# The third half chunk behind each set of scores: its remainder on GpSimd instead of VectorE

## The edit

In each phase one half chunk, the one at the phase's scores plus 3 (15, 21, 28, 33, 39 and 45), has its remainder computed by GpSimd, with the same subtraction on the same buffers. VectorE skips those six. GpSimd does the first two ahead of its work on the queries and keys of branch A and the other four behind it. TensorE waits for these six on a signal of their own, and counts them out of VectorE's.

```diff
+        by_pool = [start + 3 for start in at_scores]
...
+        def wait_rest(pe, i):
+            if i in by_pool:
+                wait(pe, self.pool_rest, by_pool.index(i) + 1)
+            else:
+                wait(pe, self.rest, i + 1 - sum(x <= i for x in by_pool))
...
-                    wait(pe, self.rest, i + 1)
+                    wait_rest(pe, i)
...
-                    wait(dve, self.rounded, i + 1)
-                    hi, lo = split[i % 3]
-                    dve.tensor_tensor(lo, source(i), hi.bitcast(F32), ALU.subtract).then_inc(*self.rest.up())
+                    if i not in by_pool:
+                        wait(dve, self.rounded, i + 1)
+                        hi, lo = split[i % 3]
+                        dve.tensor_tensor(lo, source(i), hi.bitcast(F32), ALU.subtract).then_inc(*self.rest.up())
...
+            def rest_half(i):
+                wait(pool, self.rounded, i + 1)
+                hi, lo = split[i % 3]
+                pool.tensor_tensor(lo, source(i), hi.bitcast(F32), ALU.subtract).then_inc(*self.pool_rest.up())
...
             pool.wait_ge(self.ge.sem, self.ge.count)
+            rest_half(by_pool[0])
+            rest_half(by_pool[1])
             wait(pool, self.inverted, 1)
...
             pool.tensor_tensor(v, v, w, ALU.add).then_inc(*self.keys_normed.up())
+            for i in by_pool[2:]:
+                rest_half(i)
```

More of the change, by code:

```diff
@@ L253, in __init__ @@
         self.hid_split = signal("hidden_split")
-        self.bias_flipped = signal("bias_flipped")
+        self.bias_flipped = signal("bias_flipped_or_rest_by_pool")
+        self.pool_rest = self.bias_flipped
         self.bias_saved = signal("bias_saved")
@@ L903, in mixer @@
                                      self.parts_high, self.parts_low, self.qk_turned, self.qk_saved, self.scored, self.maxed,
-                                     self.expd, self.probs_turned, self.probs_saved, self.attended, self.saved,
+                                     self.expd, self.probs_turned, self.probs_saved, self.attended, self.saved, self.pool_rest,
                                      self.keys_normed, self.squared, self.mean_ready, self.rooted, self.inverted, self.values_normed, self.lam_ready, self.sunk,
```

## The computation

```python
h = rmsnorm(x, norm_mix[l])
qa, ka, va, qb_, kb, vb, qc, kc, vc, gate_logits = jnp.split(h @ w_in[l], split_points, axis=-1)
y_a = mixer_a(...)          # softmax(q k) v for each of the three kinds of attention
y_b = mixer_b(...)
y_c = mixer_c(...)
ys = jnp.stack([y_a, y_b, y_c], axis=2)
branches = jnp.einsum('bsnw,nwd->bsnd', ys, w_branch[l])
gates = jax.nn.sigmoid(gate_logits.reshape(b, s, N_BRANCH, D_MODEL))
merged = jnp.sum(gates * branches, axis=2)
...                         # merged @ w_out[l], added to x
```

## The kernel as it stood

| What | Value |
|---|---|
| Median of the timed runs | 3236.44 us |
| Profiled execution, span | 3231.7 us |
| TensorE busy, matmuls | 2839.8 us (88%) |
| VectorE busy | 1155.2 us (36%) |
| ScalarE busy | 988.5 us (31%) |
| GpSimd busy | 173.0 us (5%) |
| Subtractions of the mixers (L1282) | 128 of 128x1024, 160.0 us in all, 1256 ns each |
| Mean granted TensorE clock | 0.948 |

### Profiler output for the unedited kernel

How to read it: one execution, slowest core, us unless ns; L and a number is a source line. 1 busy time by engine, 2 the same in 40 slices (tenths; PEclk the granted TensorE clock), 3 DMA queues, 4 the chain that set the end, 5 groups by cost and what they waited for, 6 DMA issues and landing times.

```text
span 3231.7 us, 63044 instructions
## 1 busy us (share of the span) xinstructions
PE 2839.8 (88%) x27834; PEld 1878.6 (58%) x27834; DVE 1155.2 (36%) x1576; ACT 988.5 (31%) x1508; POOL 173.0 (5%) x229
## 2 busy tenths in 40 slices
PE   8999899999998899999989888899888878776665
PEld 6777777778776777765333222345777774433322
DVE  4445555445455555423000000433444434100001
ACT  4435444444344445431100000213444431100000
POOL 0001100000002000000000000002222210000000
PEclk9999999999999999998999999999999998877777
DMA  6463234475652354412799999721000005999997
GB/s 249 175 252 143 102 121 182 173 268 183 237 190 95 115 191 180 169 60 108 306 421 421 422 421 421 323 93 71 10 16 10 10 4 229 390 421 421 421 421 324
DMA packets 100987, 708.62 MB, mean 219 GB/s; under 512 B 11604, under 2 KB 12372, under 8 KB 17280
## 3 DMA queue, kind: packets, MB, share of 16 engines
q1 hardware_dynamic: 92736, 670.80, 52.7%
q10 hardware_dynamic: 7344, 31.45, 2.6%
q0 software_dynamic: 656, 2.52, 0.2%
HBM read 703.65 MB, written 1.07 MB: 218 GB/s over the span
## 4 chain that ended last, share of the span: by engine, by line
PE 64%; DMA 20%; DVE 6%; ACT 5%; issue 3%; POOL 1%; SPq 0%; DVEq 0%; ACTq 0%; POOLq 0%
DMA weight_ring<-in_stream 20%; PE banks L643 8%; PE banks L645 7%; PE banks L644 7%; PE banks L1879 7%; PE banks L1745 3%; PE banks L959 3%; PE banks L2192 3%; PE banks L961 3%; PE banks L960 3%; PE banks L2238 2%; PE banks L2611 1%; PE banks L2598 1%; PE banks L1088 1%; PE banks L1784 1%
## 5 line engine op out<-in xcount | busy, mean ns | idle before, releaser
L1879 PE MATMUL banks<-weight_ring,scratch 128*32 128x256 f32 (+1 forms) x4456 | 602.4, 517 | 179.1 <-DMA weight_ring<-in_stream 157.8
L1879 PEld LDWEIGHTS banks<-weight_ring,scratch 128*32 128x32 f32 (+1 forms) x4456 | 189.6, 130 | 558.9 <-DMA weight_ring<-in_stream 298.9
L640 DVE TENSOR_TENSOR split_high<-weight_ring,split_high 128x1024 fp32r<-128x1024 f32 x198 | 243.4, 1230 | 283.1 <-ACT split_high L635 281.7
L635 ACT CAST split_high<-weight_ring 128x1024 fp32r<-128x1024 f32 x198 | 207.9, 1052 | 313.8 <-PE banks L645 263.5
L1282 DVE TENSOR_TENSOR split_high<-weight_ring,split_high 128x1024 fp32r<-128x1024 f32 x128 | 160.0, 1256 | 201.2 <-ACT split_high L1177 200.8
L2012 DVE TENSOR_TENSOR scratch<-scratch,banks 128x512 f32<-128x512 f32 (+1 forms) x32 | 17.7, 554 | 580.0 <-PE banks L1879 580.0
L2940 ACT COPY scratch<-banks 128x512 f32<-128x512 f32 (+2 forms) x208 | 152.8, 767 | 222.6 <-PE banks L2602 128.8
L643 PE MATMUL banks<-split_high,features_low 128*128 128x512 f32 x528 | 211.0, 400 | 4.0 <-DVE features_low L562 4.0
L645 PE MATMUL banks<-split_high,features_high 128*128 128x512 f32 x528 | 207.5, 393 | 0.0
L644 PE MATMUL banks<-split_high,features_high 128*128 128x512 f32 x528 | 207.2, 392 | 0.0
L959 PE MATMUL banks<-split_high,features_low 128*128 128x512 f32 x416 | 171.1, 411 | 19.5 <-DVE split_high L1282 16.2
(11 more groups left out here) (393 smaller groups left out, 4698.5 us busy)
## 6 DMA issues: line engine op xcount, KB each, us to landing
weight_ring<-in_stream SPq DMA_DIRECT2D x637, 1024.0 KB, 11.3
scratch<-in_kept ACTq DMA_DIRECT2D x11, 1024.0 KB, 20.0
scratch<-in_pair_rows ACTq DMA_DIRECT2D x8, 448.0 KB, 3.6
scratch<-in_lora ACTq DMA_DIRECT2D x2, 1536.0 KB, 17.6
front<-in_gain_rows ACTq DMA_DIRECT2D x5, 512.0 KB, 3.8
bias<-bias_rows POOLq DMA_DIRECT2D x1, 2304.0 KB, 14.5
scratch<-in_routing ACTq DMA_DIRECT2D x2, 1040.5 KB, 5.4
resid<-in_x SPq DMA_DIRECT2D x2, 512.0 KB, 3.8
```

Of the source, the lines that this page charges most:

```text
L635: act.copy(split[i % 4][0], source(i)).then_inc(*self.rounded.up())
L640: dve.tensor_tensor(lo, source(i), hi.bitcast(F32), ALU.subtract).then_inc(*self.rest.up())
L1879: last = pe.matmul(self.psum[q * M:(q + 1) * M, (GATE, UP, DOWN)[part], 0:W], left, w[:, j * D + q * W:j * D + (q + 1) * W], start=(k == 0 ...
```

## On the chip

Run time stayed within half a per cent, up by 0.32%.

The changed kernel took 3245.9 us (median of 20 runs, 3242.24 to 3249.62) against 3235.53 us for the kernel before on the same chip: a ratio of 1.0032, 95% interval 1.0025 to 1.0039. That is 10.4 us more, 8.1 to 12.6 by the interval. Its profiled execution spans 3247.8 us, 16.1 us more than the one of before; single executions differ by several us, and this one was the longest of the 20, so the timed runs decide the size and the trace shows where it arises.

A forecast was written before the change was run, and what follows sets the result against it. The prediction took a mixer to be bound by an engine-to-engine chain, scores to TensorE's next products. Terms of 4.2 us and 1.4 us summed to 5.6 us more; it forecast 3242.3 us (0.18% more), range 3238 to 3248 us.

The forecast's parts named there:

- The case called likeliest: Whole kernel: time stays within 0.2% of the kernel before; chance 0.51.
- slower by over 0.2%: Whole kernel: time rises by more than 0.2%; chance 0.45.
- The sum of 5.6 us: Both mixers: 4.2 us from TensorE's later starts at six places plus 1.4 us from phase 3.
- It does not bring the remainder forward: Before the moved remainder VectorE idles 3.08 us, waiting for ScalarE's rounding; GpSimd must wait for the same rounding.
- Three places a mixer, 0.7 us each: Phases 1, 5 and 6: TensorE goes on about 0.7 us later, six places in all, 4.2 us.
- the row taken for GpSimd's price: GpSimd's 128x1024 instruction from two operands, 1.90 us, where VectorE takes about 1.22 us.
- the dearer case: GpSimd at 2.25 ns a column, as in its 1280-wide addition, would make the sum 9 us or so.
- The engines take turns in phase 3, 0.7 us: Phase 3, chain to the normalised values: VectorE and GpSimd taking turns cost 0.7 us per mixer, 1.4 us in all.
- Phase 2 is swallowed, phase 4 has slack: Phase 2's loss vanishes in TensorE's 4.5 us wait for GpSimd's keys; phase 4 has slack, so neither adds time.
- VectorE gets to later steps sooner and gives it back: Phases 3 and 6: VectorE, spared a 1.2 us subtraction, gives back 4.2 us, leaving about 3236 us; no separate chance given.

## Looking back

### Why the prediction was right, and where its size was off

The forecast was 3242.3 us in a range of 3238 to 3248, and 3245.9 us were measured. The case called likeliest, a change within 0.2%, did not come; slower by over 0.2% did. (The sum of 5.6 us gives 3242.0 us, 0.3 less than the forecast.)

**The main cause.** The moved remainder takes GpSimd 2.35 us instead of VectorE's 1.23, and TensorE stands waiting for it. Its four waits for it in a mixer went from 8.1 to 12.9 us, and the kernel from 3235.5 to 3245.9 us, a ratio of 1.0032 (1.0025 to 1.0039). Two runs hold the engine and the time apart. With VectorE itself doing these subtractions twice, and GpSimd none, the kernel took 3252.09 us and the four waits 13.2 us. With GpSimd doing only 512 of the 1024 columns, in 1.28 us, it took 3235.99 us and the waits 8.5 us. It is the time that counts, not the engine. By the waits, the loss is 1.2 us at three places of each mixer and 1.3 us at a fourth, 9.8 us in all.

**"It does not bring the remainder forward": right.** The prediction read from VectorE's idle time that ScalarE's rounding, and not VectorE's queue, decides when the subtraction can begin. In the trace after, GpSimd had been idle for 33.53 us and still began only at 279.76 us, released by that rounding. Relieving VectorE, 36% busy, had nothing to give there.

**"Three places a mixer, 0.7 us each": right places, mis-sized.** The prediction let TensorE wait 0.7 us longer in phases 1, 5 and 6, where nothing hides it; GpSimd at these alone cost 8.4 us (4.9 to 11.6). The term was 2 x 3 x 0.7 = 4.2 us, and is 2 x 3 x 1.2 = 7.2 us by the waits. The step that failed is the row taken for GpSimd's price: its other 128x1024 instruction, at 1.90 us. By the source, that one multiplies by an operand broadcast over 64 columns; the moved subtraction reads two full operands and took 2.35 us. The 128x1280 addition of two full operands, 2.88 us or 2.25 ns a column, was the nearer row. The prediction gave it as the dearer case, with a sum of about 9 us, near the 10.4 that came.

It is the broadcast that makes the difference, and not the multiplication. The trace of before has three other multiplications by GpSimd (groups by shape: busy us, mean ns, idle before):

```profile
L3062 POOL TENSOR_TENSOR resid<-scratch 128x256 f32<-128x256 f32 x16 | 11.6, 726 | 1.3
...
L3034 POOL TENSOR_TENSOR resid<-scratch 128x512 f32<-128x512 f32 x8 | 10.1, 1268 | 0.7
...
L3043 POOL TENSOR_TENSOR resid<-resid,scratch 128x512 f32<-128x512 f32 x8 | 8.4, 1047 | 0.6
```

By the source, L3062 multiplies two full operands, L3034 has one operand of 128 columns that is read four times over, and L3043 has one that repeats each value over 64 columns. At 128x512 the last takes 1.05 us, the second 1.27, as long as the subtraction (1.28); and L3062's 0.73 us at 128x256 lie on the line through the subtraction's two sizes.

The Trainium skill, GPSIMD Engine Reference, section 3.1, puts a two-input addition of 2048 fp32 columns at 1.96 times VectorE's time. The trace agrees: 2.35 over 1.23 is 1.9.

**"The engines take turns in phase 3, 0.7 us": right, again 1.2 to 1.3 us.** The prediction reckoned that VectorE and GpSimd would hold each other up in phase 3. There VectorE's second remainder stands ahead of the normalised values, and TensorE's wait for them grew from 2.7 to 4.0 us. VectorE's subtraction beside GpSimd's took 2.52 us there instead of 1.23, and it ended 1.08 us after GpSimd's, as in every other phase. With GpSimd only at phases 2, 3 and 4 that wait is 3.9 us, and the time 3241.71 us (ratio 0.9999 to 1.0022, too wide to show this term by itself).

The Trainium skill, SBUF — State Buffer, section "Who interferes with whom", says that a VectorE instruction with two SBUF inputs contends with a GpSimd one that reads SBUF, and that the ports they share are an exclusive lock. The trace agrees with it: 1.08 us behind GpSimd's end is about one undisturbed subtraction (1.23 us), and it was 1.08 us no matter when VectorE's had begun.

**"Phase 2 is swallowed, phase 4 has slack": borne out.** The prediction had TensorE's next wait, for GpSimd's keys, swallow the loss of phase 2. Its wait for the remainder there grew from 1.27 to 2.44 us, but it began on the keys only 0.80 us later than before (333.58 us, before 332.78), no more than the 0.88 us that phase 1 had already cost. In phase 4 the shift between the traces did not change.

**"VectorE gets to later steps sooner and gives it back": it got there in phase 6, and nothing came of it.** This was the prediction's way to an unchanged time. In phase 6 VectorE's gating product, which had stood behind the subtraction, began right after the maxima: at 437.20 us, 0.09 us behind the start of the last small instruction, where it was 4.39 us before (430.95 to 435.34). TensorE's next products still waited for GpSimd, 3.9 us. In phase 3 it did not get there: GpSimd's subtraction held it up.

**What was not in the sum: TensorE's clock.** In the profiled executions the mixers, from their first rounding to their last, took 273.3 and 272.8 us instead of 264.8 and 263.1, that is 8.5 and 9.7 us more, where the waits explain 4.9 each. Behind the rest stand stretches at the lower of the two granted levels, 1.2 instead of 2.4 GHz: TensorE was busy 4.9 and 6.2 us longer for the same 1217 matmuls. TensorE's timeline in phase 3 of the first mixer, the kernel before and then after:

```profile
351.53 1.07 PE L1095 MATMUL banks<-ident,scratch 128*128 128x128 f32 x8 [2.74 <-DVE scratch L1367]
```

```profile
354.80 1.94 PE L1103 MATMUL banks<-ident,scratch 128*128 128x128 f32 x8 [3.98 <-DVE scratch L1376]
```

After 2.74 us of idling the eight transposes took 1.07 us, at a granted clock of 1.00; after 3.98 us, 1.94 at 0.50. The length of the wait alone does not decide it: in the second mixer of the same execution they took 1.07 us after 3.92 us, and the clock fell only behind them; with GpSimd at phases 1, 5 and 6 alone they took 1.07 us in one mixer and 1.94 in the other, both after 2.75 us. So this loss varies where the waits repeat: in that run the mixers took 268.8 and 271.5 us, 4.1 and 8.4 more than before. Mean granted clock of the first mixer, before and after (the column behind the engines' busy times):

```profile
229.00:498.00 269.00, 241.30 (x1236) 197.41 (x1236) 146.48 (x146) 129.56 (x221) 23.46 (x32) 0.97 0.35 129
```

```profile
228.70:506.50 277.80, 246.51 (x1237) 201.70 (x1237) 146.15 (x140) 130.07 (x221) 37.73 (x38) 0.94 0.35 125
```

How much of this is in the median stays open. The timed difference is 10.4 us and the waits are 9.8, which leaves about 0.6; but the mixers of the two traces differ by 18.2 us, the spans by 16.1, and other parts of the program move by several us from one execution to the next. One profile a kernel does not settle it, and that the waits come so near to the timed difference may be luck.

### What to carry to other kernels

Before work is moved to a less busy engine, look at what its first instruction waits for: if that is the input and not the engine's queue, moving it does not bring it forward, and a slower engine on the path costs the difference every time nothing later hides it. Take the other engine's price from a row with the same operands, full or broadcast, and count in that the two may hold each other up. To tell a slow instruction from a costly hand-over, give the old engine the longer time and the new engine the shorter one.

### What the runs showed of the hardware that was not expected

GpSimd's price of a 128x1024 instruction depends on its operands: 2.35 us for this subtraction of two full ones, 1.90 us for a multiplication by one that repeats each value over 64 columns. Multiplications without such an operand cost as much as the subtraction (1.27 and 1.28 us at 128x512). Between 512 and 1024 columns the subtraction went from 1.28 to 2.37 us on the mean, 2.1 ns a column with about 0.2 us of fixed cost.

A VectorE subtraction that began beside GpSimd's is listed as running for 1.55 to 2.60 us, not as waiting, and ended 1.08 us behind GpSimd's in all twelve places of the changed kernel's trace. A view of waits does not show that it was held up.

The loss on the clock was not foreseen either. In phase 3 of the changed kernel's first mixer the eight transposes ran at half the granted clock after a wait of 3.98 us, 0.87 us longer than before; in the second mixer, after 3.92 us, they did not, and the clock fell behind them.
